# The RMS factor applied where the banks are read, the phase between input and recurrence dissolved, and the decays first

## The edit

Input: h is x times the norm's weight alone; the factor is computed behind the first products and multiplied in where banks are read, along the columns for the feature-major groups (all banks by VectorE, before half of them by ScalarE) and as a scalar of the partition for the token-major ones. The first two slabs and the stored rows of the convolution are loaded by the phase before. `prep` is gone: its gate sums, its transposes (as two units of the input phase's TensorE stream) and its GpSimd work move into the input phase or into the recurrence. In the recurrence f and the HGRN2 keys come behind the first decays. The first half of w_out is loaded during the chunk of samples. The loop over the layers is unrolled.

```diff
+def input_views(m):
+    keep, m.top = m.top, m.hT_at
+    acc = [m.take(SEQ) for _ in range(AHEAD)]
+    bufs_at = m.top
+    bufs = m.take(GT * P)
+    m.take(8)
+    rest, m.top = m.top, keep
+    return acc, bufs_at, bufs, rest
...
+def load_ahead(sp, m, d, l, sig):
+    acc, _, bufs, _ = input_views(m)
+    for k in range(AHEAD):
+        sp.dma_start(acc[k], d["w_in"][l, k * P:(k + 1) * P, GD_QKV:GD_QKV + 512]).then_inc(sig["ahead_loaded"], 16)
+    sp.dma_start(bufs[0:OLD, :], d["state_gdn_conv"][l].rearrange("b j n -> (b j) n")).then_inc(sig["ahead_loaded"], 16)
...
+            load_ahead(sp, m, d, 0, sig)
+            sp.wait_ge(sig["ahead_loaded"], 16 * (AHEAD + 1))
...
             w = d["w_in"]
-            for k in range(KT):
-                slabs.load(sp, k, 0, rows_of(w, one, k, slice(GD_QKV, GD_QKV + 512)))
-                if k == 1:
-                    sp.dma_start(bufs[0:OLD, :], d["state_gdn_conv"][one].rearrange("o b j n -> (o b j) n")
-                                 ).then_inc(sig["stored_rows_loaded"], 16)
+            for k in range(AHEAD, KT):
+                sp.dma_start(slabs.raw[:, k, 0:512], rows_of(w, one, k, slice(GD_QKV, GD_QKV + 512))
+                             ).then_inc(sig[f"slot{k}_loaded"], 16)
+            for k in range(AHEAD):
+                sp.sem_inc(sig[f"slot{k}_loaded"], 16)
...
+            pe.wait_ge(sig["h_high"], 1)
+            pe.wait_ge(sig["slot0_high"], 1)
+            products(slabs.highs, h.highs)
+            pe.wait_ge(sig["h_split"], 1)
+            products(slabs.highs, h.lows)
+            slabs.wait(pe, 0, 0)
+            products(slabs.lows, h.highs)
+            slabs.all_free(pe)
+            for k in range(1, EARLY):
+                ready(k)
+                part(k, range(6))
+            pe.wait_ge(sig["rows_placed"], 1)
+            for half in range(2):
+                pe.matmul(m.bank[SPARE[half]][:, 0:HALF], m.c("ones"), m.sq_sum[:, HALF_OF[half]], start=True, stop=True
+                          ).then_inc(sig["total"], 1)
+            for i in range(NT):
+                n = tile_rows(i)
+                mm = pe.matmul(m.bank[7][0:n, HALF + i:HALF + i + 1], m.sq_sum[:, i * P:i * P + n], m.c("ones")[:, 0:1],
+                               start=True, stop=True)
+            mm.then_inc(sig["total"], 1)
+            pe.wait_ge(sig["rstd_ln"], 4)
+            for k in range(EARLY):
+                part(k, SPARE)
+            for k in range(EARLY, KT):
+                ready(k)
+                part(k, range(8))
...
         def _(pe):
-            slabs.all_free(pe)
-            norm_total(pe, m, sig, m.sq_sum)
-            pe.wait_ge(sig["rows_loaded"], 48)
...
-            pe.wait_ge(sig["stored_rows_loaded"], 16)
...
-            pe.wait_ge(sig["rstd_ln"], 2)
-            feature_group(pe, m, sig, slabs, h, 0, 0, h_base=0)
+            first_group(pe)
...
+                if kind == "turn":
+                    pe.wait_ge(sig["last_taken"], 2)
+                    n = (4, 2)[what]
+                    for half in range(2):
+                        for k in range(n):
+                            mm = pe.transpose(m.bank[2 * (u % 4) + half][0:27, k * P:(k + 1) * P],
+                                              last[:, 8 * what + n * half + k, :], m.c("ident"))
+                        mm.then_inc(sig["bank_done"], 1)
+                    continue
...
             def features(g, prompt, sample):
-                for t in (2 * mine, 2 * mine + 1):
+                def times_rstd(out, bank, cols):
+                    bank, by = (x.rearrange("p (b n) -> p b n", b=NSEQ) if len(out.shape) == 3 else x
+                                for x in (bank, rstd[:, cols]))
+                    return eng.tensor_tensor(out, bank, by, ALU.mult)
+                if mine == 0:
+                    return
+                eng.wait_ge(sig["rstd"], 1)
+                for t in range(4):
+                    taken = sig["first_banks_read" if t < 2 else "last_banks_read"]
                     eng.wait_ge(sig["bank_done"], 8 * g + 2 * t + 1)
-                    copy(prompt(t)[:, 0:HALF], m.bank[2 * t][:, 0:HALF]).then_inc(read, 1)
+                    times_rstd(prompt(t)[:, 0:HALF], m.bank[2 * t][:, 0:HALF], slice(0, HALF)).then_inc(taken, 1)
                     eng.wait_ge(sig["bank_done"], 8 * g + 2 * t + 2)
-                    copy(prompt(t)[:, HALF:SEQ], m.bank[2 * t + 1][:, 0:SEQ - HALF])
-                    copy(sample(t), m.bank[2 * t + 1][:, SEQ - HALF:HALF]).then_inc(read, 1)
+                    times_rstd(prompt(t)[:, HALF:SEQ], m.bank[2 * t + 1][:, 0:SEQ - HALF], slice(HALF, SEQ))
+                    times_rstd(sample(t), m.bank[2 * t + 1][:, SEQ - HALF:HALF], slice(SEQ, TOK)).then_inc(taken, 1)
...
-                    copy(m.tokp[0:n, i, place, half * w2:(half + 1) * w2], m.bank[2 * (u % 4) + half][0:n, 0:w2]
-                         ).then_inc(read, 1)
+                    copy(m.tokp[0:n, i, place, half * w2:(half + 1) * w2], m.bank[2 * (u % 4) + half][0:n, 0:w2],
+                         rcol[0:n, i:i + 1]).then_inc(read, 1)
...
-            act.sem_inc(sig["first_banks_read"], 4)
+            for k in range(KT):
+                if k < AHEAD:
...
+                h.high(act, k)
             nc.scalar.preload_act_table_set(EXP_LN)
-            norm_rstd(act, m, sig, rstd)
-            slabs.high(act, 0, 0)
-            for k in range(KT):
...
+            act.wait_ge(sig["total"], 3)
+            lasts = ((P, slice(0, NT - 1)), (SAMP, slice(NT - 1, NT)))
+            for half in range(2):
+                act.activation(rstd[:, HALF_OF[half]], m.bank[6 + half][:, 0:HALF], ACT.Ln, scale=1.0 / D, bias=EPS
+                               ).then_inc(sig["rstd_ln"], 1)
+            for n, cols in lasts:
+                act.activation(rcol[0:n, cols], m.bank[7][0:n, HALF + cols.start:HALF + cols.stop], ACT.Ln,
+                               scale=1.0 / D, bias=EPS).then_inc(sig["rstd_ln"], 1)
+            act.wait_ge(sig["rstd_ln"], 4)
+            act.activation(rstd, rstd, ACT.Exp, scale=-0.5).then_inc(sig["rstd"], 1)
...
+            made(0)
+            made(1)
+            for k in range(KT):
+                h.low(dve, k)
+                dve.wait_ge(sig[f"slot{k}_high"], 1)
+                dve.tensor_tensor(slabs.lows[:, k, 0:512], acc[k] if k < AHEAD else slabs.raw[:, k, 0:512],
+                                  slabs.highs[:, k, 0:512].bitcast(F32), ALU.subtract
+                                  ).then_inc(sig[f"slot{k}_split"], 1)
+                if k + 2 < KT:
+                    made(k + 2)
...
-def prep_phase(nc, m, d, l):
...
+            for i in (*range(3), NT - 1):
+                weigh_gate(pool, m, i)
...
+                for k in range(KT):
+                    sp.dma_start(ahead(m, k), rows_of(d["w_out"], bass.ds(l, 1), k, slice(0, 512))
+                                 ).then_inc(sig["ahead_loaded"], 16)
...
+                sp.wait_ge(sig["ahead_loaded"], 16 * KT)
...
-            hg_log(0)
...
             decays(0)
+            hg_log(0)
...
+            pool.memset(hqp, 0.0).then_inc(sig["hqp_cleared"], 1)
             pool.tensor_copy(Y, over_heads(ident)).then_inc(sig["eye"], 1)
+            for x in lk:
+                pool.memset(x, 0.0).then_inc(sig["lk_cleared"], 1)
+            pool.memset(mqp, 0.0).then_inc(sig["mqp_cleared"], 1)
+            for x in (m.C_ml, m.S_hg):
+                pool.memset(x, 0.0).then_inc(sig["states_cleared"], 1)
+            weigh_gate(pool, m, CHUNKS - 1).then_inc(sig["last_gate"], 1)
...
-            for j in range(2):
-                dve.tensor_scalar(f[:, j], m.hgF[:, 2 + j, 0:SEQ], lbm[:, j:j + 1], m.lbl[:, j:j + 1],
-                                  ALU.mult, ALU.add).then_inc(sig["f_raw"], 1)
-            dve.wait_ge(sig["f_raw"], 2)
-            dve.tensor_scalar(f, f, TINY, None, ALU.max).then_inc(sig["f"], 1)
...
-            for j in range(2):
-                z = m.hgF[:, 2 + j, 0:SEQ]
-                dve.tensor_scalar(z, z, lbn[:, j:j + 1], lbm[:, j:j + 1], ALU.mult, ALU.add).then_inc(sig["hk"], 1)
...
             decays(0)
+            for j in range(2):
+                dve.tensor_scalar(f[:, j], m.hgF[:, 2 + j, 0:SEQ], lbm[:, j:j + 1], m.lbl[:, j:j + 1],
+                                  ALU.mult, ALU.add).then_inc(sig["f_raw"], 1)
+            for j in range(2):
+                z = m.hgF[:, 2 + j, 0:SEQ]
+                dve.tensor_scalar(z, z, lbn[:, j:j + 1], lbm[:, j:j + 1], ALU.mult, ALU.add).then_inc(sig["hk"], 1)
+            dve.wait_ge(sig["f_raw"], 2)
+            dve.tensor_scalar(f, f, TINY, None, ALU.max).then_inc(sig["f"], 1)
+            dve.wait_ge(sig["hk"], 2)
...
+def ahead(m, k):
+    return (m.mlF if k < 4 else m.hgF)[:, k % 4, 0:512]
...
+            for k in range(KT):
+                sp.dma_start(slabs.raw[:, k, :], rows_of(d["w_out"], one, k, slice(512, 1024))
```

(83 more changed lines are left out.)

286 lines of the change are left out of this document (152 added, 134 removed).

## The computation

```python
def _rmsnorm(x, w):
    return x * lax.rsqrt(jnp.mean(x * x, axis=-1, keepdims=True) + EPS) * w

def _block(x, ...):
    h = _rmsnorm(x, norm1_w)
    proj = jnp.einsum('btd,de->bte', h, w_in)          # split into q, k, v, gates of three head groups
    # mLSTM: chunkwise scan; gated DeltaNet: conv of 4 taps, SiLU, L2 norm, chunkwise scan with a triangular
    # solve; HGRN2: f = lb + (1 - lb) * sigmoid(z), chunkwise scan with decays
    mix = jnp.concatenate([y_ml, y_gd, y_hg], axis=-1)
    x = x + jnp.einsum('bte,ed->btd', mix, w_out)
    h2 = _rmsnorm(x, norm2_w)
    gate, up = jnp.split(jnp.einsum('btd,df->btf', h2, w_gate_up), 2, axis=-1)
    x = x + jnp.einsum('btf,fd->btd', jax.nn.silu(gate) * up, w_down)
    return x, ...                                      # and the new states, the last conv rows among them
```

## Where the time went without the edit

| | |
| --- | --- |
| median of 3 runs | 1866.27 us (1864.09 to 1867.68) |
| profiled execution | 1868.13 us |
| its span | 1866.3 us, 35597 instructions |
| TensorE busy | 1723.5 us (92%) |
| VectorE busy | 969.7 us (52%) |
| ScalarE busy | 837.0 us (45%) |
| GpSimd busy | 85.5 us (5%) |
| mean granted TensorE clock | 0.961 |
| DMA | 132.68 MB, mean 71 GB/s |

### One profiled run, no edit

How to read it: one execution, slowest core, us unless ns; L and a number is a source line. 1 busy time by engine, 2 the same in 40 slices (tenths; PEclk the granted TensorE clock), 3 DMA queues, 4 the chain that set the end, 5 groups by cost and what they waited for, 6 DMA issues and landing times. The chain is left out here.

```text
span 1866.3 us, 35597 instructions
## 1 busy us (share of the span) xinstructions
PE 1723.5 (92%) x13356; PEld 1656.3 (89%) x13356; DVE 969.7 (52%) x2150; ACT 837.0 (45%) x1869; POOL 85.5 (5%) x145
## 2 busy tenths in 40 slices
PE   5999978888899999999979999799789999999998
PEld 4999968776799999999979998688659999999997
DVE  5365357766563334445452843676665444445354
ACT  5234655666353333334342465466553433333343
POOL 0020110001000000000000110100100000000000
PEclk8999989997899999999989999999789999999998
DMA  4321100004465332322043210000136633323211
GB/s 156 110 80 47 46 5 1 1 1 77 150 111 114 90 90 85 107 80 79 0 142 86 87 59 1 4 1 1 50 82 144 127 89 85 89 85 114 73 45 48
DMA packets 128708, 132.68 MB, mean 71 GB/s; under 512 B 32630, under 2 KB 95522, under 8 KB 128584
## 3 DMA queue, kind: packets, MB, share of 16 engines
q1 hardware_dynamic: 128584, 131.09, 25.9%
HBM read 121.40 MB, written 9.66 MB: 70 GB/s over the span
## 5 line engine op out<-in xcount | busy, mean ns | idle before, releaser
L331 PE MATMUL bank<-arena 128*128 128x272 f32 (+2 forms) x3392 | 985.8, 291 | 20.2 <-DVE arena L375 14.3
L333 PE MATMUL bank<-arena 128*128 128x272 f32 (+2 forms) x3392 | 983.0, 290 | 0.0
L332 PE MATMUL bank<-arena 128*128 128x272 f32 (+2 forms) x3392 | 978.6, 288 | 0.0
L331 PEld LDWEIGHTS bank<-arena 128*128 128x128 f32 x3392 | 643.4, 190 | 24.5 <-DVE arena L375 14.1
L332 PEld LDWEIGHTS bank<-arena 128*128 128x128 f32 x3392 | 644.6, 190 | 1.9 <-issue 1.9
L333 PEld LDWEIGHTS bank<-arena 128*128 128x128 f32 x3392 | 644.4, 190 | 0.0
L375 DVE TENSOR_TENSOR arena<-sbuf,arena 128x512 fp32r<-128x512 f32 x296 | 201.0, 689 | 305.1 <-ACT arena L371 305.1
L371 ACT CAST arena<-sbuf 128x512 fp32r<-128x512 f32 x296 | 179.8, 618 | 330.0 <-PE bank L333 318.4
L3117 DVE TENSOR_TENSOR arena<-sbuf,arena 128x544 fp32r<-128x544 f32 x88 | 63.8, 725 | 132.7 <-ACT arena L3041 132.7
L375 DVE TENSOR_TENSOR arena<-arena 128x512 fp32r<-128x512 f32 (+1 forms) x128 | 87.5, 703 | 77.0 <-ACT arena L371 76.4
L3041 ACT CAST arena<-sbuf 128x544 fp32r<-128x544 f32 x88 | 56.9, 647 | 156.1 <-PE bank L333 151.1
(11 more groups left out here) (400 smaller groups left out, 1874.2 us busy)
## 6 DMA issues: line engine op xcount, KB each, us to landing
sbuf<-in_w_gate_up SPq DMA_DIRECT2D x176, 256.0 KB, 3.2
arena<-in_w_in SPq DMA_DIRECT2D x96, 256.0 KB, 2.9
sbuf<-in_w_down SPq DMA_DIRECT2D x88, 256.0 KB, 2.7
arena<-in_w_in SPq DMA_DIRECT2D x32, 260.0 KB, 2.8
sbuf<-in_w_out SPq DMA_DIRECT2D x32, 256.0 KB, 4.8
sbuf<-in_state_gdn_S SPq DMA_DIRECT2D x8, 512.0 KB, 6.1
out_s_S<-sbuf SPq DMA_DIRECT2D x8, 512.0 KB
arena<-in_x_prompt SPq DMA_DIRECT2D x4, 512.0 KB, 7.1
```

The costliest lines, as they stand in the source:

```text
L331: pe.matmul(out, wH, hH, start=first, stop=False)
L332: pe.matmul(out, wH, hL, start=False, stop=False)
L333: return pe.matmul(out, wL, hH, start=False, stop=last)
```

## Forecast, written ahead of the run

TensorE, busy for 92% of the span, was taken as the bound, with gains in its idle time at seams: 4 + 6 + 12 + 10 + 4 - 1 = 35 us, giving 1831 us, between 1815 and 1848.

## Measured

Slower: a run takes 1.5% more time than it did.

The change made the kernel slower: 1894.49 us (median, 1893.65 to 1895.91), beside 1866.37 us for the kernel before, measured along with it. The ratio is 1.0152, with a 95% interval of 1.0136 to 1.0168. The forecast was 1831 us, between 1815 and 1848.

What follows compares the result with a forecast made beforehand.

Steps and rivals of the forecast that it cites:

- the phase between: Between input and output of a layer's input phase and recurrence: 6.8 us, seam included, goes; net 5 us a layer, 10 us.
- The strongest way to a slower time: Five groups of each layer: VectorE, reading all feature banks, falls behind TensorE; 4 us a group, 1871 us; slower overall 0.04.
- Start of the input phase: Earlier first products, with the factor out of the way and slabs at hand: net 4 us in layer 1, 6 in layer 2.
- Start of the output phase: TensorE's waits for split slabs shrink with w_out at hand: about 6 us a layer, 12 us.
- The recurrence: At its start, moving f behind the decays gains 2 us a layer, 4 us; less if HGRN2 keys arrive last.
- The setup: Before layer 1, loads ahead cost about 1 us.

## Afterwards

### Why the prediction was wrong

The main cause: the small phase that was dissolved (`prep`, between input and recurrence) also told ScalarE which activation table to hold. Before the change a line of it, which loads the joint table of exponentials and logarithms, made the last table load ahead of the recurrence, so the logarithms and exponentials of the recurrence and of the chunk of samples ran without a load. The change took that line out with the body of the phase. The input phase has such a line too, but SiLUs and sigmoids come behind it, so ScalarE now enters the recurrence with the table of SiLU, and loads stand before single logarithms and exponentials: 46 of 1.28 us in these stages, 59 us of ScalarE. These four stages (two of each) are 46 us longer, and the rest of the kernel 20 us shorter. Both directions were tried. With that one line put back, at the start of the recurrence, the changed kernel took 1851.0 us and not 1894.5 us. With that one line taken out of the kernel before, and nothing else, it took 1917.6 us and not 1868.3 us. With the line put back for the chunk of samples alone, 18 of the loads went and 18.5 of the 43.5 us: 1876.0 us.

Most of what the loads take lies on the path. With 44 loads fewer the time fell by 43 us, about 1 us for a load of 1.28 us. TensorE waits for ScalarE in these stages, for the scaled outputs of the recurrence above all (27.1 us in all, 10.4 us with the line); and of the 43.6 us between the profiled spans without and with the line 11.3 us are products that run longer, at a mean granted clock of 0.956 and not 0.967. The Trainium skill, "ScalarE: Activation LUTs", section "What ACT_TABLE_LOAD costs", gives about 1283 ns for a load and about 1380 ns more for a drain. The trace agrees on the load; it shows no drain behind it here, since the next activation starts 0.02 us after the load's end (323.52 + 1.28 = 324.80, then 324.82).

The step of the prediction that failed is its term for the phase between, "net 5 us a layer": the phase was weighed as time on ScalarE's timeline, 6.8 us from its first instruction to the recurrence's, and not as what it leaves behind for the next stages. The prediction has no term for the table, so it put at nothing what measured 43 us. The strongest way to a slower time that it named, VectorE falling behind in the feature groups, was not the cause: TensorE waits for that reading of the banks 0.3 us in the whole trace of the changed kernel.

The rest of the sum, tested in the changed kernel with that one line put back, where it came to 17 us and not 35:

- Start of the input phase, predicted 4 and 6 us: right in the sum. With the factor computed ahead of the first products again, the input phases were 4.9 and 4.7 us longer and the kernel took 1859.3 and not 1851.0 us.
- Start of the output phase, predicted 12 us in two layers: right in the sum, 6.9 and 4.2 us by the traces. Only a part of it is the load ahead, though; with the load put back into the output phase the kernel lost 5.6 us (7.0 us by the two output phases of the traces).
- The phase between, predicted 5 us a layer: apart from the table, given back. The input stages with `prep` are shorter by 6.2 and 5.5 us, of which the earlier start has nearly all. The seam that went is paid for by a wait that the prediction didn't have: the change convolves four and not five tiles behind each of two feature groups, the rest fall among the token-major units, with their SiLU and its table loads, and the slabs behind them are split late. TensorE waits 4.2 us a layer for them. With five tiles again the kernel came from 0.9910 to 0.9858 of the time before, though VectorE, which now reads all feature banks, then holds TensorE up for 2.2 us a layer at another place.
- The recurrence, predicted 2 us a layer: nothing in the time. With the old order of f, keys and decays the time is the same (0.9915 and 0.9910 of before), and with TensorE's product of the keys moved behind the start of the solve too (0.9907). The new order brings the solve forward by 0.8 us a layer and not 2, and slower products at its start take most of that back. With the product of the keys moved, TensorE's wait for the keys (5.3 us in two layers) goes, and its wait for the next operand of VectorE rises from 1.5 to 8.3 us; that fits VectorE as the limit there, which is busy for 4.96 of the 5 us from 255. The stage itself is even 1.8 and 0.9 us longer than before. A part of that may be TensorE's clock: before, its half rate fell on the start of the recurrence (0.50 from 255 to 260 us, the solve from 265.8 us at 1.00), after the idle phase between; now the engine waits for VectorE at the head of the recurrence and is granted 0.50 just when the solve begins (260 to 265 us). Products of constants in those waits held the clock at 1.00 there and took 0.7 and 0.9 us off the stages, but the time moved by less than its uncertainty. So what the clock does is shown in the rows, and what it costs is not shown in the time.
- The setup, predicted 1 us: 0.4 us in the changed kernel, 0.7 us with the line put back.

A version that beats both kernels exists: the change with the line put back, five tiles a group, the table held in the norms too, and TensorE kept busy at the start of the recurrence took 1835.5 us, 0.9841 of before (0.9828 to 0.9855).

### What to carry to other kernels

When a phase is dissolved, list what it leaves behind for the stages after it (activation table, clock, cleared tiles) beside the time it takes, and look for each removed line that sets such a state; after the change, count the table loads by line before anything else. Work that is moved out of a seam lands in the streams of the engines that feed TensorE, so look there for the slab that will now be split late. An operand that is computed earlier gains little while the same engine owes the next one.

### What the runs showed of the hardware

- Whether a logarithm and an exponential can follow each other without a load hung on one line far ahead: with the joint table held, ScalarE ran two stages of 172 and 47 us without a load; without it, there were 23 loads of 1.28 us a layer.
- TensorE's granted clock fell to 0.50 (1.2 of 2.4 GHz) at the start of the solve, behind its waits for VectorE at the head of the recurrence, and stayed at 1.00 there when products of constants filled these waits. In the kernel before, 0.50 lay at 255 to 260 us, ahead of the solve, which ran at 1.00: here the removed seam went with a half rate that moved onto the solve.
- A wait of 2.2 us between two feature groups left the clock at 1.00 in three runs and at 0.96 (mean of 40 us) in another, with the same order of TensorE's work there. Two of the three were granted 0.89 to 0.93 from 30 to 60 us instead. Layer 1's input phase took 219.5 us in the run with 1.00 throughout these stretches and 221.5 to 222.3 us in the others, so single microseconds differ from run to run.
